# Gate tiles and the first branch's output product as unsplit fp32 matmuls beside attention, preparation and norm; a modulation round moved into attention

### What does this kernel compute?

```python
def first_block(...):                       # 16 meta tokens + 256 tokens, D = 1024
    xn = rms_norm(h, norm_mix)
    proj = xn @ w_in                        # q, k, v | rw (1824) | gate_sb (1024) | gate_rw (1024)
    y_sb = stick_breaking_attention(q, k, v)          # 8 heads of 64
    rw = token_shift(rw, mu_rw)
    ...
    y_rw = rwkv7_recurrence(...)            # 8 heads, chunks of 64
    y_rw = (group_norm_heads(y_rw) + bonus) * g
    merged = (sigmoid(gate_sb) * (y_sb @ w_sb_out)
              + sigmoid(gate_rw) * (y_rw @ w_rw_out))
    h = h + merged @ w_out
    h = h + (silu(gate) * up) @ w_ffn_out

def second_block(x, c, ...):
    mod = silu(c) @ w_ada + b_ada           # 6 x 1024 values
    ...                                     # delta rule mixer, HGRN mixer, mixture of 64 experts
```

### What does the change do?

The 16 gate tiles and the 8 tiles of `y_sb @ w_sb_out` leave the merge. They become *side tiles*, made from unsplit fp32 operands (`side_tile`, L708 of the changed kernel), 8 or 4 products of 128 by 128 weights with 256 columns for each. Their order is `SIDE`: gates 0 to 2, the 8 tiles of the first branch, gates 3 to 15. Three run in attention between scores and suffix sums, 13 in the preparation, 8 in the norm. ACT copies them out (`side_copy`) and applies the sigmoids later, to 2048 columns at once for the first eight gates; the merge multiplies with the stored gates. The weight list is reordered (gate piece, `w_sb_out`, three gate pieces, `w_rw_out`), and SP loads the third and fourth gate piece in the preparation.

The first modulation round moves from the preparation to attention, with six buffers: four pieces behind each head's suffix sums, the transposes and the addition at the end. The scores use three banks in turn, since bank 3 takes the round's sums.

The norm works on 256 columns in place of 272 and on pairs of tiles of 512, and shares one block with the merge, which keeps 16 tiles. The buffer `K2tok` and some others move in memory.

```diff
+        gate_slot = {}
+        for i, c0 in enumerate((3360, 3872, 4384, 4896)):
+            if i == 1:
+                SB_OUT = len(plan)
+                plan.append((CT, D, columns(a["w_sb_out"][0], 0, D)))
+            gate_slot[i] = len(plan)
+            plan.append((KD, 512, columns(w_in, c0, c0 + 512)))
+        RW_OUT = len(plan)
...
+        ADA_SLOTS = (6, 6, 6)
...
+        SIDE = [("gate", m) for m in range(3)] + [("part", j) for j in range(KD)] + [("gate", m) for m in range(3, 2 * KD)]
+        IN_ATTENTION, IN_FRONT = 3, 16
+        for i in range(4):
+            slot_freed[gate_slot[i]] = s_side, SIDE.index(("gate", 4 * i + 3)) + 1
+        slot_freed[SB_OUT] = s_side, SIDE.index(("part", KD - 1)) + 1
+        side_at = [(6, 0), (6, 1), (7, 0)] + [((4, 5, 6, 7, 4, 7, 1, 2, 3, 7, 1, 2, 3)[t], 0) for t in range(IN_FRONT - IN_ATTENTION)]
+        side_at += [(4 + t // 2, t % 2) for t in range(KD)]
...
+        def side_tile(pe, t):
+            kind, m = SIDE[t]
+            n, col, x = (gate_slot[m // 4], m % 4, xnT) if kind == "gate" else (SB_OUT, m, y_sb)
+            await_slot(pe, n)
+            if IN_ATTENTION <= t < IN_FRONT:
+                before = [i for i in range(IN_ATTENTION, t) if side_at[i] == side_at[t]]
+                if before:
+                    pe.wait_ge(s_sidec.sem, copied(before[-1]))
+            for k in range(plan[n][0]):
+                mm = T.matmul(side_psum(t), slot(n)[:, k, col * P:col * P + P], x[:, k, N_META:T1], start=(k == 0), stop=(k == plan[n][0] - 1))
+            s_side.on(mm)
...
+        def side_copy(act, t):
+            kind, m = SIDE[t]
+            act.wait_ge(s_side.sem, t + 1)
+            to = side_gates[:, m, :] if kind == "gate" else side_part[:, m, :] if m < 6 else side_top[:, m - 6, :]
+            s_sidec.on(S.activation(to, side_psum(t), ACT.Copy))
...
+            @block.sync
+            def _(sp):
+                for n in range(ROUND):
+                    ada_load(sp, ada_w, n)
...
+                def pieces(count):
+                    for _ in range(count):
+                        ada_use(pe, ada_w, next(used), bank[3])
+
                 for h in range(HEADS):
                     lo = DH * (h % 2)
-                    if h >= 4:
-                        pe.wait_ge(s_zm.sem, h - 3)
+                    if h >= 3:
+                        pe.wait_ge(s_zm.sem, h - 2)
                     for i, (c, q0, n) in enumerate(SEG):
-                        m = T.matmul(bank[h % 4][:, c:c + n], kT[lo:lo + DH, h // 2, i * P:i * P + P],
+                        m = T.matmul(bank[h % 3][:, c:c + n], kT[lo:lo + DH, h // 2, i * P:i * P + P],
...
+                for t in range(IN_ATTENTION):
+                    side_tile(pe, t)
                 for h in range(HEADS):
                     sums(h)
                     if h >= 2:
                         out_(h - 2)
+                    pieces(4)
...
                 out_(HEADS - 2)
                 out_(HEADS - 1)
+                ada_turn(pe, ada_w, 0, bank[0])
...
+                act.wait_ge(s_side.sem, 2)
+                s_sidec.on(S.activation(side_gates[:, 0:2, :], side_pair(0), ACT.Copy))
+                side_copy(act, 2)
...
-                for n in range(ROUND):
-                    ada_load(sp, ada_w, n)
+                load_slots(sp, gate_slot[3] + 1)
...
+                for t in range(IN_ATTENTION, IN_ATTENTION + 5):
+                    side_copy(act, t)
...
-                for n in range(9):
-                    ada_use(pe, ada_w, n, bank[7])
+                for t in range(IN_ATTENTION, IN_ATTENTION + 5):
+                    side_tile(pe, t)
...
-                for n in range(9, 14):
-                    ada_use(pe, ada_w, n, bank[7])
+                side_tile(pe, IN_ATTENTION + 5)
+                pe.wait_ge(act_s.sem, act_s.value + 4)
+                for t in range(IN_ATTENTION + 6, IN_ATTENTION + 8):
+                    side_tile(pe, t)
...
-                    pe_s.on(T.matmul(bank[j][:, 0:T1], blk64, work[:, j, :], start=True, stop=True))
-                for n in range(14, ROUND):
-                    ada_use(pe, ada_w, n, bank[7])
-                ada_turn(pe, ada_w, 0, bank[6])
+                    pe_s.on(T.matmul(bank[(4, 5, 6, 0)[j]][:, 0:T1], blk64, work[:, j, :], start=True, stop=True))
+                for t in range(IN_ATTENTION + 8, IN_FRONT):
+                    side_tile(pe, t)
...
+                for first, x in ((0, y_rw), (2, rk)):
+                    for j in range(CT):
+                        mm = T.matmul(bank[first + j // 2][:, (j % 2) * T2:(j % 2) * T2 + T2], blk64, x[:, j, N_META:T1], start=True, stop=True)
+                        if j % 2:
+                            pe_s.on(mm)
+                side_tile(pe, IN_FRONT)
...
+                for t in range(IN_FRONT + 1, len(SIDE)):
+                    side_tile(pe, t)
...
+                s_sidec.on(S.activation(side_gates, side_gates, ACT.Sigmoid))
+                for t in range(IN_FRONT, IN_FRONT + NORM_BEFORE, 2):
+                    late_gates_out(act, t)
...
-        project([xnT[:, :, N_META:T1], y_sb[:, :, N_META:T1], y_rw[:, :, N_META:T1], None], T2,
-                [(7 + m // 4, (m % 4) * P, P, 0) for m in range(2 * KD)]
-                + [(SB_OUT + i, m * P, P, 1 + i) for i in range(2) for m in range(KD)]
-                + [(W_OUT + m // 4, (m % 4) * P, P, 3) for m in range(KD)],
-                merge, 7, 8, parts, owner=lambda m: "act" if m < 2 * KD else "dve",
-                between={"act": merge_act, "dve": merge_dve, "pool": add_squares}, late={3: s_mlo})
...
+            project([y_rw[:, :, N_META:T1], None], T2,
+                    [(RW_OUT, m * P, P, 0) for m in range(KD)] + [(W_OUT + m // 4, (m % 4) * P, P, 1) for m in range(KD)],
+                    merge, RW_OUT, 3, parts, owner=lambda m: "dve", rows_from=KD, block=block,
+                    between={"act": merge_act, "dve": merge_dve, "pool": add_squares, "act_first": last_gates_out, "dve_first": gate_part, "pe": merge_pe},
+                    late={1: s_mlo})
```

411 lines of the change are left out of this document (225 added, 186 removed).

### What did one profiled run look like?

One profiled execution on the slowest core, in us unless ns is written; L12 is line 12 of the kernel. 1 busy time (PEld: TensorE's weight loads), 2 busy tenths in 40 slices (PEclk: granted clock), 3 DMA queues, 4 the chain that ended last, 5 costly groups with the idle time before them and its releaser, 6 DMA issues. The chain is left out here.

```text
span 1634.9 us, 30940 instructions
## 1 busy us (share of the span) xinstructions
PE 1470.6 (90%) x12777; PEld 1220.1 (75%) x12777; DVE 979.6 (60%) x1509; ACT 675.0 (41%) x934; POOL 146.3 (9%) x257
## 2 busy tenths in 40 slices
PE   6978688798999989986577799999999999999996
PEld 5976387798999989965467767777777777777773
DVE  5555564557777357762756545655666666566564
ACT  4332332546544344622445234344444444444442
POOL 8000000001000001000111201111111100111100
PEclk9996599899999999985788989999999999999998
DMA  7431400245555466640423858888889999988884
GB/s 252 166 121 58 149 4 4 103 155 181 197 190 194 125 140 140 174 170 26 157 93 136 314 201 340 338 323 332 330 331 342 338 338 339 339 336 328 341 327 155
DMA packets 114236, 352.54 MB, mean 216 GB/s; under 512 B 9737, under 2 KB 33504, under 8 KB 97456
## 3 DMA queue, kind: packets, MB, share of 16 engines
q1 hardware_dynamic: 103744, 317.85, 54.2%
q0 software_dynamic: 8240, 27.40, 5.5%
q10 hardware_dynamic: 2112, 5.31, 0.9%
HBM read 347.25 MB, written 3.28 MB: 214 GB/s over the span
## 5 line engine op out<-in xcount | busy, mean ns | idle before, releaser
L3178 DVE TENSOR_TENSOR weights_lo<-raw_weights,weights_hi 128x2048 fp32r<-128x2048 f32 x99 | 223.8, 2288 | 82.8 <-ACT weights_hi L3064 82.8
L3064 ACT ACTIVATE weights_hi<-raw_weights 128x2048 fp32r<-128x2048 f32 x99 | 185.4, 1909 | 25.9 <-DMA raw_weights<-in_w_gate 20.5
L2854 PE MATMUL bank<-x_hi,weights_hi 128*128 128x256 f32 x544 | 154.9, 285 | 0.0
L2855 PE MATMUL bank<-x_lo,weights_hi 128*128 128x256 f32 x544 | 154.8, 285 | 0.0
L2856 PE MATMUL bank<-x_hi,weights_lo 128*128 128x256 f32 x544 | 154.7, 284 | 0.0
L365 PE MATMUL bank<-in_x_hi,in_w_hi 128*128 128x256 f32 (+2 forms) x456 | 133.3, 292 | 3.6 <-DVE in_w_lo L314 3.6
L365 PE MATMUL bank<-in_x_hi,in_w_lo 128*128 128x256 f32 (+2 forms) x456 | 131.7, 289 | 0.0
L365 PE MATMUL bank<-in_x_lo,in_w_hi 128*128 128x256 f32 (+2 forms) x456 | 131.5, 288 | 0.0
L2934 PE MATMUL bank<-raw_weights,gathered_pair 128*64 128x512 f32 x512 | 113.4, 595 | 0.0
L1411 DVE TENSOR_TENSOR ffn_weights_lo<-weight_ring,ffn_weights_hi 128x2048 fp32r<-128x2048 f32 x33 | 75.6, 2292 | 53.4 <-ACT ffn_weights_hi L1406 53.4
L2854 PEld LDWEIGHTS bank<-x_hi,weights_hi 128*128 128x128 f32 x544 | 105.3, 194 | 2.3 <-issue 1.6
(11 more groups left out here) (647 smaller groups left out, 3643.1 us busy)
## 6 DMA issues: line engine op xcount, KB each, us to landing
raw_weights<-in_w_gate SPq DMA_DIRECT2D x64, 1024.0 KB, 8.6
raw_weights<-in_w_up SPq DMA_DIRECT2D x64, 1024.0 KB, 9.4
raw_weights<-in_w_down SPq DMA_DIRECT2D x64, 1024.0 KB, 8.1
weight_ring<-in_w_in SPq DMA_DIRECT2D x17, 2048.0 KB, 9.4
mixer_memory<-in_w_ada SPq DMA_DIRECT2D x96, 256.0 KB, 3.8
weight_ring<-in_w_ffn_in SPq DMA_DIRECT2D x22, 1024.0 KB, 6.2
weight_ring<-in_w_ffn_out SPq DMA_DIRECT2D x5, 2048.0 KB, 7.7
weight_ring<-in_w_out SPq DMA_DIRECT2D x4, 2048.0 KB, 7.7
```

The costliest lines, as they stand in the source:

```text
L2854: T.matmul(out_, hi[:, d, cut], x_hi[:, d, :], start=(d == 0), stop=False)
L2855: T.matmul(out_, hi[:, d, cut], x_lo[:, d, :], start=False, stop=False)
L3064: S.activation(w_hi[:, n % 4, :], raw_w[:, k % RAW, :], ACT.Copy).then_inc(s_hi.sem, 1)
L3178: V.tensor_tensor(w_lo[:, n % 4, :], raw_w[:, k % RAW, :], w_hi[:, n % 4, :].bitcast(F32), ALU.subtract).then_inc(s_lo.sem, 1)
```

### What were the times without the change?

| | us |
|---|---|
| median of 3 runs | 1639.28 (1638.56 to 1642.56) |
| span of the profiled execution | 1634.9 |
| TensorE busy | 1470.6 (90%) |
| VectorE busy | 979.6 (60%) |
| ScalarE busy | 675.0 (41%) |
| attention stage, from the span's start | 104.8 to about 152 |
| preparation | 151.9 to 202.7 |
| chunk stages | 202.7 to 280.2 |
| norm and first splits of the merge | 280.2 to 300.5 |
| merge | 300.5 to 397.6 |

### What did the forecast say?

TensorE was taken to bound the merge, with idle room in attention, preparation and norm. Attention +5.2, preparation -5.3, chunk stages -0.8, norm and merge -41.2 give -42.1 us: 1597.2 us, own range 1589 to 1609 (chance 0.66).

### What happened to the run time?

Faster: a run takes 2.9% less time than it did.

The median of four runs of the changed kernel is 1591.25 us (1583.46 to 1599.51), beside 1638.92 us for the kernel before (four runs); the ratio is 0.9707, interval 0.9666 to 0.9748. The forecast of 1597.2 us, 0.974 of the time before, lies inside that interval, and the time inside the forecast's own range. The kernel was timed a second time beside the experiments: 1594.59 us, ratio 0.9741 (0.9709 to 0.9772).

What follows compares the result with a forecast made beforehand.

Steps and rivals of the forecast that it cites:

- What bounds the kernel, and where it has room: Whole kernel: TensorE bounds the merge mostly; attention, preparation and norm leave it some 50 us with nothing to do.
- 0.217 us for an unsplit instruction: Side tiles: cost of one fp32 instruction of 256 columns at full clock, doubled from 128-column products 0.11 us apart.
- Attention +5.2 us: Attention: three gate tiles and the moved modulation round, at the high clock throughout, end it at 157.2 instead of 151.9 us.
- should a piece still be late: Attention: 280 GB/s needed against 343 seen with six buffers; a late piece would delay only the next sums.
- Preparation -5.3 us: Preparation: all 32 pieces leave, 13 side tiles come in; the stage ends near 197.3 instead of 202.6 us.
- Chunk stages -0.8 us: Chunk stages: a gain of 0.8 us because they start at the high clock instead of the low one.
- Norm and merge -41.2 us: Norm bound by TensorE's queue, 38.2 us; merge 38.0 us after losing 24 tiles, ending at 356.4 instead of 397.59 us.
- The sum: Whole kernel: +5.2 - 5.3 - 0.8 - 41.2 = -42.1 us, giving 1597.2 us.
- attention at the low clock: Rival, attention: heads take 7 instead of 3.75 us at the low clock, +26 us, 1623 us; chance 0.14.
- Exposed loads: Rival, side tiles: weight loads not overlapped, 0.32 us an instruction, +27 us, 1624 us; chance 0.10.
- slower than before: Rival: side tiles run at 0.43 us an instruction in attention, preparation and norm, +90 us, 1687 us; chance 0.04.
- Pieces late: Rival, attention: six buffers bring only what three did, so it ends at 169.5 us, +12 us, 1609 us; no separate chance.

Runs made afterwards that it cites:

- e5_widths: Changed kernel with extra products of 256 to 32 columns, new or same weights, ahead of seven norm gate tiles; 16 instructions took 3.45 us at 256, 1.70 at 32.
- the repeat: The changed kernel run again unedited beside the experiments; 1594.59 us, ratio to before 0.9741, attention 58.2 us.
- e8_twelve_buffers: Changed kernel with twelve buffers instead of six for the first modulation round; attention 49.5 us against 58.0.
- e10_norm_tiles_cut: Changed kernel with the norm's eight gate tiles cut to the first of their row blocks; norm 17.5 us instead of 37.7.
- e2_pieces_early: Changed kernel with 18 of 32 pieces moved around attention's three gate tiles, two behind each of the first seven heads; 1590.63 us, ratio to before 0.9753.
- e1_no_round: Changed kernel without the first modulation round in attention (pieces, transfers, transposes, addition); attention 42.4 us against 58.0.
- b1_before_again: The kernel before the change, run again unedited; attention 50.9 us against 43.9 in its first profile.

### Why was the prediction right, point by point?

- **What bounds the kernel, and where it has room**: right, with different sizes. Preparation hid all or nearly all of its tiles, the norm the smaller part, attention 5.4 us. The "some 50 us" without work in attention, preparation and norm are 11.3 + 20.5 + 9.3 = 41.1 by the earlier trace rows; they come to 51 only with the chunk stages. No later term was taken from that sum.
- **0.217 us for an unsplit instruction**: right (0.215), with a little luck: instructions of the earlier trace rows start 0.112 us apart, twice that is 0.223, and `e5_widths` shows why doubling overshoots, since at 128 columns the load and no longer the product sets the pace. The choice of the earlier trace rows over the earlier trace rows decided the forecast; why the gate product takes 0.31 us an instruction (0.63 us a written product after, 0.65 before) was not tried.
- **Attention +5.2 us**: wrong, +14.1. The step that failed is "now TensorE comes from scores and side tiles with no gap, and I take the high clock from the start". The clock fell inside the scores, at about 111 us, with TensorE busy: +1.2 us beyond the 0.8 for the banks (a term that no row stood behind; it is 1.2 at the high clock), +2.1 in the tiles. The second is "should a piece still be late": I compared mean rates (280 against 343 GB/s) and never asked how many pieces six buffers hold when the transfers stand still for 16 us. Waits of 3.3 us and the low clock behind them made the stretch from first sum to stage end 37.2 us instead of 31.6, +5.6. Together 8.9 us. Against the other profile of the kernel before (50.9 us) the same attention is +7.1: the term stood on a starting value that itself moves by 7 us.
- **Preparation -5.3 us**: -7.3, and -5.7 in the repeat. The head norms were to start 1.8 us late; they started 23.46 us into the stage, as before (23.48). The low-rank products no longer stood behind late pieces and began 0.8 us sooner, they took 5.3 us instead of 5.9, and the three tiles took 6.4 us where I had 6.7. In the repeat, at the low clock for longer, the head norms did start 1.6 us late, and by the copy on ScalarE shown above so did the exponentials.
- **Chunk stages -0.8 us**: not seen in the profiled pair (+0.3). The stage took 76.1 to 76.3 us, 1.2 to 1.4 less than before, in seven of the twelve kernels with the changed structure, with clock 1.00, and 77.0 to 78.1 in the others, with 0.96 to 0.98.
- **Norm and merge -41.2 us**: right in mechanism and nearly in size, -40.0. The first product of the merge came 37.7 us after the norm's start (38.2 forecast). The merge took 39.7 us instead of 38.0 to its last product; in the repeat, 38.2. Both hold a wait of 1.64 us for a split of `merged`, as the kernel before does (1.65), and only in the first did the clock fall behind it (0.66 from 343 to 348 us). The vector chain ended 17.2 us after the norm's start, hidden as said.
- **The sum**: -42.1 against -44.2, by chance for the most part: 9 us missed in attention, 12 won in code that didn't change. To these come 2.6 us outside the span (the first median stood 4.4 us above its span; the changed kernel's execution took 1.8 us more than its own).
- **The rivals**: attention at the low clock is half true, and of both kernels: all heads but the last in one profile of the kernel before, two heads in the changed one. Exposed loads are refuted. Of "slower than before" there was no sign. "Pieces late", placed at 1609 us, was the nearest to the truth in attention: it put the end at 169.5 us, and attention ended at 166.0 in the old count. Its reason was another, though: a rate of three buffers, where the rate was enough and the stock at the start was not. It got a place in the own range and no chance of its own.

### What carries over to other kernels?

Work that is dearer where it lands can still pay, if it lands beside a chain that another engine bounds: check by cutting it out, as with the preparation's tiles, whether the stage gets any shorter, and compare at the same clock, since the cut can change that too. For transfers that feed a burst of work, count buffers against the burst, not only mean rates. And before a difference of two profiles is given a cause, look at how much the unchanged code differs between them; here that was a quarter of the whole gain.

### What did the runs show of the hardware?

- An fp32 instruction with 128 by 128 weights costs 0.215 us at 256 columns, 0.111 at 128, 0.108 at 64 and 0.106 at 32. The same weights again save nothing (3.45 us for 16 instructions at 256 columns, 1.74 at 64), since a load is issued for each product.
- The clock fell inside the scores or just behind them in all runs but one, with TensorE busy except in the first profile of the kernel before (near 116 us, 1.5 us after the scores), at a moment that varied: near 111 us in the changed kernel and most others, 114 to 115 in `e5_widths`, 115 to 116 in `e8_twelve_buffers` and `e10_norm_tiles_cut`, never in `e2_pieces_early`. Where the scores began between 107.8 and 108.1 us (those last three and the first profile of the kernel before) it held to 115 us or beyond; where they began at 108.4 or later it had fallen by 115. Transfers have no part in it (`e1_no_round` has none there). That less than 1 us at the start goes with it is an observation, and its cause was not tried.
- The Trainium skill (TensorE: Matmul & The Clock Gate, Part 1) says that activity releases the throttle. The traces show that busy time alone doesn't raise the clock: TensorE was busy 32.85 of 32.9 us at 0.50 in `b1_before_again`, from 122.5 to 155.4 us, on the heads' sums and outputs, while the dense tiles of 128 by 256 rose to 1.00 within 5 us in every run in which they began low.

```profile
122.50:155.40 32.90, 32.85 (x120) 28.31 (x120) 9.57 (x18) 8.39 (x14) 0.00 (x0) 0.50 0.00 0
```
